# RWKV tokens of the lower-half heads: a TensorE transpose in place of a matmul with the identity

### What does this kernel compute?

```python
def rwkv7_recurrence(r, w, k, v, kk, a, S0):
    def step(S, xs):
        rt, wt, kt, vt, kkt, at = xs
        sa = jnp.einsum('bhvk,bhk->bhv', S, -kkt)
        S = S * wt[:, :, None, :] + sa[..., None] * (kkt * at)[:, :, None, :] + vt[..., None] * kt[:, :, None, :]
        return S, jnp.einsum('bhvk,bhk->bhv', S, rt)

    xs = (jnp.moveaxis(r, 1, 0), jnp.moveaxis(w, 1, 0), jnp.moveaxis(k, 1, 0),
          jnp.moveaxis(v, 1, 0), jnp.moveaxis(kk, 1, 0), jnp.moveaxis(a, 1, 0))
    S, y = lax.scan(step, S0, xs)
    return jnp.moveaxis(y, 0, 1), S
```

### What does the change do?

In `tokens`, the blocks on partitions 0 to 63 are turned by `nc.tensor.transpose`; those on partitions 64 to 127 are still turned by a matmul with the identity. Order, waits, PSUM places and the copy stay as they are: 108 of 216 matmuls become transposes.

```diff
@@ -1786,7 +1786,11 @@
                             for r in rows2():
                                 for k, src in enumerate((BK[r, p, 0, cols], BK[r, p, 1, cols], zr[r, 8 + p, cols])):
                                     e = 192 * (p % 2) + 64 * k
-                                    last = mm(bank(4)[r, e:e + 64], src, ident[r, r])
+                                    to = bank(4)[r, e:e + 64]
+                                    if r.start == 0:
+                                        last = nc.tensor.transpose(to, src, ident[r, r])
+                                    else:
+                                        last = mm(to, src, ident[r, r])
                         last.then_inc(S("rk_tok"), 1)
```

### What did one profiled run look like?

One profiled execution on the slowest core, in us unless ns is written; L12 is line 12 of the kernel. 1 busy time (PEld: TensorE's weight loads), 2 busy tenths in 40 slices (PEclk: granted clock), 3 DMA queues, 4 the chain that ended last, 5 costly groups with the idle time before them and its releaser, 6 DMA issues.

```text
span 1702.1 us, 35492 instructions
## 1 busy us (share of the span) xinstructions
PE 1634.4 (96%) x14994; PEld 1571.9 (92%) x14994; DVE 1051.2 (62%) x1539; ACT 490.0 (29%) x717; POOL 857.9 (50%) x721
## 2 busy tenths in 40 slices
PE   7999999889999999999999999999999999999997
PEld 6999987778988999999999999977899999999996
DVE  4935876757566677776623249876677777764012
ACT  5003325401152433333310041222324333333001
POOL 4745576478016544444467657400564444444663
PEclk9989998999999999999999999988999999999999
DMA  5211220210261222222222222274222222222232
GB/s 195 75 62 63 75 108 1 76 52 38 50 235 62 95 77 84 86 75 85 85 79 79 80 74 85 94 210 124 88 95 75 86 77 84 86 75 79 80 90 87
DMA packets 50686, 149.21 MB, mean 88 GB/s; under 512 B 17552, under 2 KB 19232, under 8 KB 48416
## 3 DMA queue, kind: packets, MB, share of 16 engines
q1 hardware_dynamic: 50592, 147.91, 27.1%
HBM read 127.58 MB, written 19.13 MB: 86 GB/s over the span
## 4 chain that ended last, share of the span: by engine, by line
PE 65%; POOL 5%; DVE 5%; issue 3%; DMA 1%; ACT 1%; SPq 1%; ACTq 0%; DVEq 0%; POOLq 0%
PE PP L280 64%; DVE arena L267 2%; POOL dual L267 2%; POOL rowbuf L267 1%; POOL dual_r L267 1%; DMA w_ring<-in_w 1%; SPq L545 1%; DVE rstd L267 1%; DVE hT_r L270 0%; DMA y_scratch<-arena 0%; DVE hT L270 0%; PE PP L1755 0%; DVE arena L1029 0%; DVE arena L1028 0%; DVE arena L270 0%
## 5 line engine op out<-in xcount | busy, mean ns | idle before, releaser
L280 PE MATMUL PP<-arena_r,dual_r 128*128 128x288 f32 (+1 forms) x6428 | 1112.5, 297 | 18.0 <-POOL arena_r L267 8.1
L280 PEld LDWEIGHTS PP<-arena_r,dual_r 128*128 128x128 f32 (+1 forms) x6428 | 959.3, 188 | 23.2 <-issue 12.0
L280 PE MATMUL PP<-hT_r,dual_r 128*128 128x288 f32 (+1 forms) x2176 | 644.9, 296 | 0.0
L267 POOL TENSOR_TENSOR dual_r<-w_ring,dual_r 128x1024 fp32r<-128x1024 f32 (+1 forms) x198 | 484.7, 2448 | 43.3 <-ACT dual_r L2041 23.8
L280 PEld LDWEIGHTS PP<-hT_r,dual_r 128*128 128x128 f32 (+1 forms) x2176 | 408.7, 188 | 1.2
L267 POOL TENSOR_TENSOR dual_r<-w_ring,cst 128x1024 fp32r<-128x1024 f32 (+1 forms) x104 | 195.9, 1884 | 399.9 <-PE PP L280 257.1
L270 DVE SCALAR_TENSOR_TENSOR rowbuf<-rowbuf,convp 128x592 f32<-128x592 f32 x176 | 269.2, 1530 | 91.3 <-ACT rowbuf L2067 90.7
L280 PE MATMUL PP<-arena 64*64 64x64 f32 (+9 forms) x3608 | 197.3, 252 | 20.7 <-issue 5.4
L280 PEld LDWEIGHTS PP<-arena 64*64 64x64 f32 (+3 forms) x3608 | 173.9, 144 | 40.5 <-issue 20.3
L2041 ACT ACTIVATE dual_r<-w_ring 128x1024 fp32r<-128x1024 f32 (+1 forms) x92 | 97.3, 1058 | 343.1 <-PE PP L280 343.1
L267 DVE TENSOR_TENSOR xT<-PP,xT 128x576 f32<-128x576 f32 x32 | 24.2, 758 | 245.6 <-PE PP L280 245.6
(11 more groups left out here) (293 smaller groups left out, 1398.0 us busy)
## 6 DMA issues: line engine op xcount, KB each, us to landing
w_ring<-in_w SPq DMA_DIRECT2D x150, 512.0 KB, 3.4
w_ring<-in_w_down SPq DMA_DIRECT2D x32, 448.0 KB, 3.3
w_ring<-in_w_down SPq DMA_DIRECT2D x16, 512.0 KB, 3.5
xT<-in_x SPq DMA_DIRECT2D x8, 576.0 KB, 7.6
gy_scratch<-dual SPq DMA_DIRECT2D x1, 2304.0 KB, 9.0
dual<-gy_scratch SPq DMA_DIRECT2D x1, 2304.0 KB, 13.8
out_y<-hT SPq DMA_DIRECT2D x4, 576.0 KB
xT<-in_C SPq DMA_DIRECT2D x1, 2064.0 KB, 7.5
```

The costliest lines, as they stand in the source:

```text
L267: return eng.tensor_tensor(out, a, b, op)
L280: return nc.tensor.matmul(out, lhsT, rhs, start=start, stop=stop)
```

### How long did it take before?

| | |
|---|---|
| time, median of 3 runs | 1701.29 us (1700.7 to 1703.49) |
| profiled execution | 1703.88 us, its span 1702.1 us |
| mean granted TensorE clock | 0.977 of full speed |
| TensorE matmul (PE) busy | 1634.4 us, 96% of the span |
| GpSimd (POOL) / VectorE (DVE) / ScalarE (ACT) busy | 857.9 / 1051.2 / 490.0 us |
| TensorE's share of the chain that ended last | 65% |
| ScalarE's token copies (L2261), first and last start | 321.9 and 471.0 us, 18 of them, 0.49 us each |
| one TensorE record, 64x64 with 64 columns / transpose of 128 columns | 0.218 / 0.273 us (medians) |
| TensorE busy, 400 to 421 us / 440 to 460 us | 19.72 of 21 us / 19.36 of 20 us, clock 1.00 |

### What was expected?

TensorE was taken to set the pace where the change acts; 0.3 to 0.75 us for each of 18 half-steps, less 0.5 us of slack, made 5 to 13 us, likeliest 8: 1709 us predicted, range 1699.5 to 1717.

### What happened to the run time?

The kernel now needs 0.83% more time.

The changed kernel takes 1715.87 us (median of 6 runs, 1709.02 to 1721.67), the kernel before 1701.99 us in runs beside it: a ratio of 1.0083, 95% interval 1.0063 to 1.0102. The profiled execution of after took 1712.59 us, its span 1710.8 us.

A forecast was written before the change was run, and what follows sets the result against it.

The forecast's parts named there:

- the lower and the upper half no longer run side by side: Token half-steps on TensorE: overlap expected lost, 0.7 + 6 x 0.065 = 1.1 us, 0.3 more than before.
- The forecast price of a passage: TensorE, between 64-row matmuls and transposes: start gaps of 0.15 and 0.20 us, about 0.1 us a passage, four a half-step.
- 0.3 to 0.75 us a half-step: Token stage: added time from lost overlap and four passages, for each of 18 half-steps.
- the sum: Whole kernel: 0.3 to 0.75 us for each of 18 half-steps, less 0.5 us of slack: 5 to 13 us, likeliest 8.
- 0.5 us of slack: TensorE stood idle 0.54 us before 421.65 us, so work added earlier has that much slack.
- 0.3 us of lost overlap: Each token half-step on TensorE: 1.1 us once the halves no longer overlap, 0.3 more.

The follow-up runs named there:

- two passages: Against the changed kernel: in each half-step all six transposes first, then the six upper matmuls; 1707.2 us, ratio 1.0033 to the kernel before.
- twelve passages: Against the changed kernel: one transpose and one upper matmul in turn in each half-step; 1750.36 us, ratio 1.0314 to the kernel before.
- matmuls in two blocks: Against the changed kernel: matmuls for the transposes, six lower ones of both head pairs, then six upper; 1704.0 us, ratio 1.0006 to the kernel before.

### Why was the prediction right in direction and too small in size?

The main cause of the 0.83% (+13.9 us; interval 0.63 to 1.02%) is that TensorE now passes 72 times between transposes and 64x64 matmuls: four passages in each of 18 half-steps of the token stage. The order of the same instructions alone moves the time: with two passages a half-step the kernel took 1707.2 us, with four 1716.2, with twelve 1750.4, against 1698.5 with none, 4.3 to 4.4 us for each passage that a half-step has. Most of it comes by way of the clock. The lower clock took 45.9 us of the span in place of 34.0, some 12 of the 16.5 us by which the mean spans of those runs differ; the longer half-steps themselves left 4.6.

- The forecast that the lower and the upper half no longer run side by side was right. Before, 24 records started 0.032 us apart; after, blocks of three transposes and three matmuls (six records) follow one another. With the lower half's blocks left out, the half-steps of a chunk were together only 0.17 us shorter than before: side by side, they had been nearly free.
- The forecast price of a passage, about 0.1 us, was right: 0.13 us, by two and by twelve passages alike. The next block's first weight load starts 0.07 us after the last one has ended, and its first matmul 0.15 us after the last one's start, where before one started every 0.03 us. The Trainium skill's "TensorEngine Tiling (Array Packing)", Key Properties, says that a change of tiling mode drains the engine. The trace agrees in the gaps, but doesn't show that a passage is such a change: it gives transposes and matmuls alike as 64*64. The gaps don't need a transpose: plain matmuls of 64 rows by 128 columns in the transposes' place made them too, 0.15 and 0.20 us, and the kernel took 1751.4 us.
- The forecast range of 0.3 to 0.75 us a half-step held: 0.70 us, from chunks that took 17.63 us in place of 16.24 at the full clock.
- The step that failed is the sum, 18 half-steps less 0.5 us of slack, "5 to 13 us, likeliest 8", for a time of 1709 us. It has three wrong terms. The half-step was taken too small: 8 us is 0.47 us a half-step ((8 + 0.5)/18), where the forecast's own 0.3 us of lost overlap and four passages of 0.1 add up to the 0.7 that was measured. The slack was larger: 18 x 0.70 = 12.6 us of longer half-steps raised the full-clock time (span times mean clock) by only about 2 to 5 us, from 1663.7 to 1668.3 in runs side by side and to 1665.6 in the first ones. TensorE's wait of 0.54 us for GpSimd at 421 us and its idle 1.83 us at 429 us are gone after the change. Of the intervals between the copies of neighbouring chunks, the three up to 405 us in which the clock was about the same in both kernels grew by 0.43, 0.27 and nothing, the two behind 440 us by 1.39 each. And the lower clock had no term at all, though it took the most, some 12 us. A sum of 12.1 us with neither correction would have come near the measured 13.9 by luck, as the errors in slack and clock nearly cancel; so it is luck in part that 1715.87 us lies inside the forecast range, 1699.5 to 1717.
- The clock's fall goes with the passages. By their order alone the mean clock was 0.976 with two, 0.973 with four and 0.960 with twelve, against 0.980 with none; the first steps are small beside the spread of single runs (0.971 to 0.983 in the kernel before). In the profiled executions it lies in the recurrence: between 300 and 500 us the clock was 0.97 before, 0.94 with two passages, 0.95 and 0.91 with four and 0.82 with twelve, and with twelve it fell in or just behind the token stages. Fewer records as such don't do it: with the lower half left out and no passage, the clock there was 0.97, as before. Nor does losing part of the overlap: matmuls in two blocks, without a passage, had 0.97. How a passage comes to lower the clock was not tried and stays open.
- The profiled execution shows less, 8.7 us by span: the time to the end of the recurrence grew by some 10 us, and the second layer's mixer took about 2 us less, with 6.8 us less at the lower clock than in the profiled run of before. The change doesn't touch that stage.

### What carries over to other kernels?

Where small matmuls on different parts of the array run side by side, a transpose or a matmul of another shape between them, be it one that is cheaper by itself, can cost a passage each way (0.13 us here) and the overlap. Count passages, not records, and if such instructions are needed, put them in one block. A time at TensorE's pace has two parts, the time at full clock and what the lower clock takes: take the mean granted clock of several runs into the sum, since PE's busy time shows neither gaps of 0.1 us nor a halved clock.

### What did the runs show of the hardware?

- A 64x64 transpose of 4-byte floats is one record of 0.216 us where a matmul has two of 0.218 us, its weight load 0.108 us for 0.135. With the lower half's six blocks first and the upper half's six behind them, a half-step with transposes was 0.07 us shorter (1.94 us from copy to copy, with two passages) than one of matmuls alone (2.01 us).
- A matmul record of 64 rows by 128 columns takes 0.11 us from start to start with 64 streamed columns, one of 64x64 0.058 us.
- The kernel before, with no change at all, spreads over 15.6 us in 19 runs (1696.5 to 1712.1), with a standard deviation of 4.9 us; span times mean clock has one of 1.7 us, so most of that spread is the clock's.
